# Four token blocks in turn through the chunk inversions, and the second batch of attention logits ahead of the last value products

**Profile.** The page is one execution under the profiler, slowest core; times in us unless marked ns, Lnnn a source line. Parts: engine busy times, 40 slices in busy tenths (PEclk is TensorE's granted clock), DMA queues, the critical chain, the costliest instruction groups (busy, mean ns, idle before and its releaser), DMA issues.

```text
span 2103.5 us, 31665 instructions
## 1 busy us (share of the span) xinstructions
PE 2078.7 (99%) x13097; PEld 1679.5 (80%) x13097; DVE 1027.0 (49%) x1391; ACT 775.4 (37%) x1058; POOL 380.1 (18%) x343
## 2 busy tenths in 40 slices
PE   9999999999999999999999999999999999999999
PEld 7888888877777888888888888887777778888887
DVE  5433333688765643433343433336887655334322
ACT  5222222465555422222232222224755554222211
POOL 1110011105034501001111010121051345111000
PEclk9999999999999999999999999999999999999999
DMA  5222222322120322222222222223212112222222
GB/s 195 86 97 100 95 91 95 123 82 79 55 79 21 103 97 100 100 95 90 98 99 100 100 100 93 93 102 115 81 63 92 41 44 97 100 100 89 94 103 75
DMA packets 30645, 192.40 MB, mean 91 GB/s; under 512 B 3216, under 2 KB 5392, under 8 KB 11984
## 3 DMA queue, kind: packets, MB, share of 16 engines
q1 hardware_dynamic: 30160, 189.80, 26.2%
q10 hardware_dynamic: 384, 1.14, 0.1%
HBM read 188.70 MB, written 2.10 MB: 91 GB/s over the span
## 4 chain that ended last, share of the span: by engine, by line
PE 86%; DVE 8%; ACT 4%; issue 1%; POOL 1%; DMA 0%; SPq 0%; DVEq 0%; ACTq 0%; POOLq 0%
PE psum L989 27%; PE psum L991 26%; PE psum L990 26%; DVE wl L1900 1%; PE psum L1460 1%; PE psum L1445 1%; PE psum L1414 1%; ACT wh L1528 1%; PE psum L1305 1%; PE psum L1302 1%; DVE acc L1983 1%; DVE wrk L1998 1%; DVE XL L1915 1%; DVE m L1996 1%; DVE gkT L2012 0%
## 5 line engine op out<-in xcount | busy, mean ns | idle before, releaser
L989 PE MATMUL psum<-XH,wh 128*128 128x512 f32 x1904 | 755.3, 397 | 10.9 <-DVE wl L1900 3.9
L991 PE MATMUL psum<-XH,wl 128*128 128x512 f32 x1904 | 742.2, 390 | 0.0
L990 PE MATMUL psum<-XL,wh 128*128 128x512 f32 x1904 | 742.1, 390 | 0.0
L989 PEld LDWEIGHTS psum<-XH,wh 128*128 128x128 f32 x1904 | 357.6, 188 | 107.5 <-issue 23.5
L991 PEld LDWEIGHTS psum<-XH,wl 128*128 128x128 f32 x1904 | 357.7, 188 | 75.9
L990 PEld LDWEIGHTS psum<-XL,wh 128*128 128x128 f32 x1904 | 358.0, 188 | 71.3 <-issue 1.0
L1908 DVE TENSOR_TENSOR wl<-raw,wh 128x2048 fp32r<-128x2048 f32 x88 | 201.7, 2292 | 159.4 <-ACT wh L1533 159.4
L989 PE MATMUL psum<-HH,wh 128*128 128x512 f32 x704 | 273.9, 389 | 0.0
L990 PE MATMUL psum<-HL,wh 128*128 128x512 f32 x704 | 273.9, 389 | 0.0
L991 PE MATMUL psum<-HH,wl 128*128 128x512 f32 x704 | 273.9, 389 | 0.0
L1528 ACT ACTIVATE wh<-raw 128x2048 fp32r<-128x2048 f32 (+1 forms) x88 | 161.7, 1837 | 303.6 <-PE psum L991 303.5
(11 more groups left out here) (255 smaller groups left out, 1940.2 us busy)
## 6 DMA issues: line engine op xcount, KB each, us to landing
raw<-weights SPq DMA_DIRECT2D x143, 1024.0 KB, 4.8
raw<-weights SPq DMA_DIRECT2D x32, 896.0 KB, 4.4
xT<-xt SPq DMA_DIRECT2D x4, 512.0 KB, 6.3
memT<-memt SPq DMA_DIRECT2D x2, 1024.0 KB, 4.7
out<-xT SPq DMA_DIRECT2D x8, 256.0 KB, 6.1
stripsA<-strip_table SPq DMA_DIRECT2D x2, 768.0 KB, 6.8
raw<-weights SPq DMA_DIRECT2D x2, 512.0 KB, 6.6
stripsB<-strip_table SPq DMA_DIRECT2D x2, 512.0 KB, 6.9
```

The lines of the kernel that those rows point to most:

```text
L989: pe.matmul(out_ap, a_hi, b_hi, start=first, stop=False)
L990: pe.matmul(out_ap, a_hi, b_lo, start=False, stop=False)
L991: return pe.matmul(out_ap, a_lo, b_hi, start=False, stop=last)
```

**Old kernel.**

| what | value |
|---|---|
| median of three runs | 2107.09 us |
| profiled execution, its own time | 2105.42 us |
| its span | 2103.5 us |
| TensorE busy | 2078.7 us (99%) |
| VectorE busy | 1027.0 us (49%) |
| ScalarE busy | 775.4 us (37%) |
| GpSimd busy | 380.1 us (18%) |
| chain that ended last, share of PE | 86% |

**Computes.**

```python
...
for l in range(DEPTH):
    x = x + 0.5 * swiglu(rms_norm(x, ffn1_norm[l]), ffn1_w_gate[l], ffn1_w_up[l], ffn1_w_down[l])
    h = rms_norm(x, mix_norm[l])
    ...
    out_a = dsa_attention(qa, ka, va, q_idx, ik, w_idx, rel_bias).reshape(B, T, DSA_W)
    out_b = gdn_mixer(gq, gk, gv, gz, ga, gb, gdn_conv[l], gdn_A_log[l], gdn_dt_bias[l], gdn_out_norm[l])
    ...
    out_c = memory_attention(mq, mem_kv, mem_q_norm[l], mem_k_norm[l])
    x = x + jnp.concatenate([out_a, out_b, out_c], axis=-1) @ w_out[l]
    ...
# inside the gated delta rule, for every chunk of 64 tokens and every head:
lower = jnp.where(strict, jnp.einsum('bhncd,bhnsd->bhncs', k_beta, k) * decay, 0.0)
t_mat = jnp.eye(C, dtype=jnp.float32) + lower
u = lax.linalg.triangular_solve(t_mat, v_beta, left_side=True, lower=True, unit_diagonal=True)
w = lax.linalg.triangular_solve(t_mat, k_beta * jnp.exp(g_cum)[..., None],
                                left_side=True, lower=True, unit_diagonal=True)
...
```

**Change tried.** The inversions no longer take blocks 0 and 1 and then 2 and 3, but all four blocks at every level, in three pairs of banks: blocks 0 and 3 share 4/5, the other two take 6/7 and 2/3 in an order that depends on the level. Banks 2/3 also hold the head sums (`hs`), so that these are put behind named levels. The filling of 1.78 behind each of 16 steps becomes 3.6 behind each of 8 levels, and norm factors, weight splits and selection rounds are put by a table. In the slots, the logits of batch 1 (`att 1`) go ahead of the last 9.0 of value products, the copy of the last group goes behind a weight split, the split of weight unit 16 waits for the last read of the unit before and no longer for the group's end, the output rounds of the first bank start with two rounds on one bank and go on to slot 7, and the selection rounds are spread 0, 0, 0, 2, 2, 2, 1, 1.

```diff
-INVERSION = [("rows",), ("decay", 0), ("decay", 1), ("kq", 0), ("kq", 1), ("decay", 2), ("decay", 3), ("kq", 2), ("kq", 3)]
-for _g in range(2):
-    INVERSION += [("t", _g)] + [("n", _g, _j) for _j in range(LEVELS)] + [("w", _g)]
+INVERSION = [[("t", _b) for _b in range(NB)]] + [[("n", _j, _b) for _b in range(NB)] for _j in range(LEVELS)]
+INVERSION += [[("w", _b) for _b in range(NB)]]
+SUMS_BEHIND = {0: 9, 4: 11, 7: 13}
+INVERSION_BANK = {s: (4, 2, 6, 4)[i] if lv in SUMS_BEHIND else (4, 6, 2, 4)[i]
+                  for lv, steps in enumerate(INVERSION) for i, s in enumerate(steps)}
+BEHIND_LEVEL = ((("hs", 9), ("rs", 8), ("rs", 9)),
+                (("ap", 8), ("ap", 9), ("sq", 10)),
+                (),
+                (("sq", 11), ("hi", 13, 0, KD), ("lo", 13, 0, KD // 2)),
+                (("hs", 11), ("rs", 10), ("rs", 11), ("lo", 13, KD // 2, KD)),
+                (("ap", 10), ("ap", 11), ("sq", 12)),
+                (("sq", 13), ("hi", 14, 0, KD), ("lo", 14, 0, KD // 2)),
+                (("hs", 13), ("rs", 12), ("rs", 13), ("lo", 14, KD // 2, KD)))
+ROUNDS_BEHIND = (2, 1, 3, 2, 2, 1, 2, 1)
...
-    spread(FIRST_ROUNDS, 1, range(2, 7), 0)
-    spread(SECOND_ROUNDS, 1, [*late, late[-1]], 1)
-    for slot, part, k0 in ((7, "hi", 0), (8, "lo", 0), (9, "hi", KD // 2), (11, "lo", KD // 2)):
+    first = [2] * 5 + [3] * 5 + [4] * 4 + [5] * 4 + [6] * 4 + [7] * 2
+    second = [8] * 3 + [9] + [s for s in range(10, N_SLOTS - 2) for _ in range(2)] + [N_SLOTS - 2, N_SLOTS - 1]
+    spread(FIRST_ROUNDS, 2, first, 0)
+    spread(SECOND_ROUNDS, 1, second, 1)
+    for slot, part, k0 in ((8, "hi", 0), (9, "lo", 0), (10, "hi", KD // 2), (12, "lo", KD // 2)):
...
+    for steps, events, n in zip(INVERSION, BEHIND_LEVEL, ROUNDS_BEHIND):
+        put(*steps)
+        put(*events)
+        sel(n)
+        pull(3.6, False)
...
-        if p == PAIR_SLOTS[slot][0]:
+        if p == PAIR_SLOTS[slot][0] and slot != 1:
             order.append(("att", slot))
...
         if p == 1:
-            pull(9.0)
-            put(("hi", 16, 0, KD // 2))
-        if p == 2:
-            put(("gsplit", 0), ("hi", 16, KD // 2, KD), ("lo", 16, 0, KD // 2), ("gsplit", 1))
-        if p == 3:
-            put(("hi", 17, 0, KD // 2), ("lo", 16, KD // 2, KD), ("gsplit", 2))
...
+            put(("att", 1))
+            pull(9.0, last=False)
+            put(("hi", 16, 0, KD // 2), ("hi", 16, KD // 2, KD), ("ev", N_GROUPS - 1), ("lo", 16, 0, KD // 2),
+                ("lo", 16, KD // 2, KD), ("gsplit", 0), ("hi", 17, 0, KD // 2), ("gsplit", 1))
...
-            if slot < 8:
-                sel(1)
+            sel((0, 0, 0, 2, 2, 2, 1, 1)[slot] if slot < 8 else 0)
...
+                                if gi == N_GROUPS - 1 and k == V_SPLIT - 1:
+                                    mm.then_inc(S["vh_done"], 1)
...
                             if (r, i) in STARTS and nth_bank in (1, 2):
-                                pe.wait_ge(S["je_done"], JOBS_BEFORE[2])
+                                pe.wait_ge(S["je_done"], JOBS_BEFORE[1] + nth_bank * len(BATCHES[1]))
...
+                        if slot == 3:
+                            weighted_values(0)
                         i = slot
                         if i < N_BATCHES:
...
```

More of the change, by code:

```diff
@@ L127, with emptied, last_on @@
 LEVELS = 6
-INVERSION = [("rows",), ("decay", 0), ("decay", 1), ("kq", 0), ("kq", 1), ("decay", 2), ("decay", 3), ("kq", 2), ("kq", 3)]
-for _g in range(2):
-    INVERSION += [("t", _g)] + [("n", _g, _j) for _j in range(LEVELS)] + [("w", _g)]
-SELECTING = [s for s in INVERSION[:9] if s != ("kq", 2)] + [s for s in INVERSION[9:] if s[0] != "t"]
+SETUP = [("rows",), ("decay", 0), ("decay", 1), ("kq", 0), ("kq", 1), ("decay", 2), ("decay", 3), ("kq", 2), ("kq", 3)]
+INVERSION = [[("t", _b) for _b in range(NB)]] + [[("n", _j, _b) for _b in range(NB)] for _j in range(LEVELS)]
[12 more added lines that the diff above has]
+ROUNDS_BEHIND = (2, 1, 3, 2, 2, 1, 2, 1)
+def emptied(step):
+    level = [s for steps in INVERSION for s in steps]
+    bank, last = INVERSION_BANK[step], None
+    for s in level[:level.index(step)]:
+        if INVERSION_BANK[s] == bank:
+            last = s
+    return last
+def last_on(bank, level):
+    return [s for s in INVERSION[level] if INVERSION_BANK[s] == bank][-1]
 RECURRENCE = [("u",)]
@@ L359, in _order, with pull @@
     debt = 0.0
-    def pull(target):
+    def pull(target, follow=True, last=True):
         nonlocal debt
@@ L375, in pull @@
             debt -= cost
-            if k == KD - 1:
+            if k == KD - 1 and last:
                 order.append(("ev", gi))
+                if not follow and (name, c) != ("dk", 1):
+                    continue
                 for u, last in LAST_OF_UNIT.items():
@@ L387, in pull @@
                                       (3, ("ap", nj - 1)), (4, ("ap", nj))])
-    for i, step in enumerate(INVERSION):
+    for i, step in enumerate(SETUP):
         order.append(step)
-        if step in SELECTING:
+        if step != ("kq", 2):
             sel(1)
[L393 to L396, removed]
+        pull(0.7 if i < 6 else 1.3)
         if i == 0:
             put(("vt", 2), ("vt", 3))
+    for x in [x for _, x in later if x[0] == "lo"]:
+        order.append(x)
+    later.clear()
+    for steps, events, n in zip(INVERSION, BEHIND_LEVEL, ROUNDS_BEHIND):
[3 more added lines that the diff above has]
+        pull(3.6, False)
+    later += [(0, ("ap", 12)), (1, ("ap", 13))]
+    later.sort(key=lambda x: x[0])
     for step in RECURRENCE:
@@ L412, in _order @@
             put(("sum", NB - 1))
-            pull(1.0)
+            pull(1.0 + 0.5 * (fill[0][2] < V_SPLIT - 2))
             put(("out", NB - 1))
+            assert fill[0][2] >= V_SPLIT
         if p == 1:
-            pull(9.0)
-            put(("hi", 16, 0, KD // 2))
-        if p == 2:
-            put(("gsplit", 0), ("hi", 16, KD // 2, KD), ("lo", 16, 0, KD // 2), ("gsplit", 1))
-        if p == 3:
-            put(("hi", 17, 0, KD // 2), ("lo", 16, KD // 2, KD), ("gsplit", 2))
[L422 to L425, removed]
+            put(("att", 1))
+            pull(9.0, last=False)
+            put(("hi", 16, 0, KD // 2), ("hi", 16, KD // 2, KD), ("ev", N_GROUPS - 1), ("lo", 16, 0, KD // 2),
+                ("lo", 16, KD // 2, KD), ("gsplit", 0), ("hi", 17, 0, KD // 2), ("gsplit", 1))
         if p == PAIR_SLOTS[slot][-1]:
+            if slot == 2:
+                put(("gsplit", 2), ("hi", 17, KD // 2, KD), ("lo", 17, 0, KD // 2))
+            elif slot == 3:
+                put(("lo", 17, KD // 2, KD))
             put(*EARLY.get(slot, ()))
-            if slot < 8:
-                sel(1)
+            sel((0, 0, 0, 2, 2, 2, 1, 1)[slot] if slot < 8 else 0)
     put(*TAIL)
@@ L439 @@
 GDN_COUNTS = dict(eg_ps=3, eg_done=3, tg_done=4, el_done=1, qe_done=1, dt_ps=4, dt_done=4, dm_done=4, kn_ps=4,
-                  kn_done=4, kq_ps=4, lt_done=4, start_done=12, n_ps=28, n_done=24, f_done=20, x_done=4, w_ps=4,
+                  kn_done=4, kq_ps=4, lt_done=4, start_done=12, n_ps=28, n_done=24, f_done=20, x_done=4, gc_ps=1, vh_done=1, w_ps=4,
                   w_done=4, vp_ps=8, vn_done=8, es_ps=7, s_ps=7, s_done=7, sd_done=6, o_ps=8, oc_done=4,
@@ L446, in nth @@
 def nth(b, j):
[L448 to L458, removed]
+    return NB * j + b + 1
 def row_half(par, ch, j):
@@ L586 @@
 nq_sq nq_ss nq_r nq_done conv_done silu_done
-v_t v_done gc_ps gc_ready row_ps row_ready
+v_t v_done gc_ready row_ps row_ready
 jl_done jm_done je_done jtr_done jp_even jp_odd jv_done
@@ L888, in gdn @@
                                                ).then_inc(S["start_done"], 1)
-                        elif kind == "n" and at_ == (0, 1):
+                        elif kind == "n" and at_ == (1, 0):
                             pool.wait_ge(S["eg_done"], of("eg_done", 3))
@@ L953, in round_weights @@
                         u = U0 + U_MIX + v
-                        pool.wait_ge(S["pj_done"], LAST_OF_UNIT[U_MIX + v - 2] + 1)
+                        if v == 16:
+                            pool.wait_ge(S["vh_done"], of("vh_done", 1))
+                        else:
+                            pool.wait_ge(S["pj_done"], LAST_OF_UNIT[U_MIX + v - 2] + 1)
                         pool.wait_ge(landed[u % 2], landed_value(u))
@@ L1118, in head_sums @@
                                 pe.wait_ge(S["nq_r"], nj - 1)
-                            if nj == 9:
-                                pe.wait_ge(S["v_done"], NB)
+                            if nj == SUMS_BEHIND[0]:
+                                pe.wait_ge(S["n_done"], of("n_done", last_on(2, 0)[1] + 1))
+                            elif nj == SUMS_BEHIND[4]:
+                                pe.wait_ge(S["n_done"], of("n_done", nth(last_on(2, 4)[2], 4)))
+                            elif nj == SUMS_BEHIND[7]:
+                                pe.wait_ge(S["w_done"], of("w_done", last_on(2, 7)[1] + 1))
```

(168 more changed lines are left out.)

**Forecast.** TensorE, 99% busy, was taken to bound the kernel, so only idle time, clock and changes between kinds of work could move it. Sum: 2107.1 - 5.8 - 3.2 + 1.0 = 2099.1 us, range 2092 to 2106 us.

**Effect.** Run time stayed within half a per cent, up by 0.27%.

The changed kernel takes 2112.57 us (median of eight runs, 2110.83 to 2115.07) against 2107.05 us before (eight runs): a ratio of 1.0027, 95% interval 1.0018 to 1.0037. The forecast was 2099 us. So what follows reads stretches rather than the total.

A forecast was written before the change was run, and what follows sets the result against it.

The forecast's parts named there:

- fewer changes save 3.2 us: Inversions: eight changes fewer each way between filling and small products in each layer, at 0.2 us, save 3.2 us.
- late copies cost about 1 us: Inversions: block 3 needs block 0's bank copied, and VectorE's three selection rounds may delay copies: about 1 us lost.
- VectorE's selection rounds as the danger: Inversions: three selection rounds behind one level may hold up the bank copies on VectorE; about 1 us lost.
- the first slots gain about 5.8 us: First attention slots: about 2 us idle and 1.8 us clock saved in layer 0, about 2 us in layer 1.
- The remaining wait: First attention slots: VectorE's two splits and two `gsplit`s in a row should leave about half a microsecond of waiting.
- The other side: Copies lag about 0.5 us at most levels, 8 us; later slots return the gain: about 2111 us; slower by over 0.2%: 0.09.

**Why the prediction was wrong.**

The change was forecast to bring 2099.1 us and took 2112.57 us, 5.5 us more than before. The main cause of the measured outcome is new waiting of TensorE in the inversions: with their change alone the kernel took 2113.78 us against 2106.96 us, 6.8 us slower, while the change of the slots alone moved it by -0.9 us, less than can be told. Two steps of the forecast failed: the waits in the inversions were put at 1 us, and the later slots were put at nothing.

**Failed: "in the inversions, fewer changes save 3.2 us and late copies cost about 1 us".** The saving is there. In layer 1 the inversions grew by 3.8 us while TensorE's idle time in them grew by 4.8 us (6.30 against 1.50 us), and three more value products, started 0.17 us apart, fall into them (20 instead of 17). 3.8 - 4.8 - 0.5 leaves -1.5 us for eight changes fewer each way, against 1.6 us forecast per layer. The same sum for the two layers of the kernel with the changed inversions alone gives 2.1 and 1.3 us, so the saving is known to about half a microsecond. What was mis-sized is the waiting, 1 us forecast for both layers, 3.8 + 4.8 = 8.6 us measured. It has three parts, 10.7 us together, from which go some 2 us of small waits that the kernel before had in its own inversions and this one has not:

- Late copies, 2.2 us in each layer, at one level (n 3). The forecast named VectorE's selection rounds as the danger, at the level with three of them. The wait came at the level that follows two rounds and a weight split: VectorE stood idle 2.88 us in its queue for ScalarE's half of the split, and the two rounds behind it, some 2.5 us, pushed the next level's masked copies back. With the rounds ahead of the split, in the whole change, the wait was gone and the kernel took 2109.04 us instead of 2112.57 us.
- GpSimd's masks, 1.7 us in each layer, not in the forecast at all. The transpositions of blocks 2 and 3 used to come some 30 us after those of blocks 0 and 1. Now they follow at once, and block 3's wait: GpSimd makes two masks per block, in 1.0 us each, the one that block 3 waits for in 1.97 us, and ends it at 511.11 us, with TensorE ready at 509.5 us.
- Stalls inside a level, 0.9 to 1.1 us each, one in layer 0 and two in layer 1, for which the profile names no releaser. They lie in the last of the four blocks, in runs of small products that are now twice as long.

With half of the filling put between the two pairs of blocks of a level, in the changed inversions alone, the last two went (one stall of 0.56 us stayed), but the kernel still took 2112.54 us against 2106.96 us: the late copies remained, 2.5 us in each layer, and most of the saved changes of work were given back. With the rounds ahead of the split as well, it took 2106.4 us against 2106.11 us before. So these waits, with the clock behind them, are the whole loss as far as can be told. What the stalls come from stays open.

A part of the loss in the profiled execution is clock. Around the late copies of layer 0 the mean granted clock over 45 us (505 to 550 us) is 0.96, where before it is 1.00: 1.8 us of full-clock time. In layer 1 a like wait cost no clock, and the stretch grew as much, with one stall more. In the profile of the changed inversions alone the wait of layer 0 cost no clock either, and that execution, the fastest of seven, still took 2111.02 us, so the clock is not the main part.

**Held in the main, and then lost elsewhere: "the first slots gain about 5.8 us".** With the logits of the second batch ahead of the value products, TensorE's idle time in the first 20 us of slots fell from 2.70 and 4.21 us to 2.16 us in each layer, and the granted clock of layer 0 rose from 0.91 to 1.00, which is 1.8 us. That is 0.5 + 1.8 + 2.1 = 4.4 us. In layer 0 about 2 us of idle time were forecast to go and 0.5 us went: before, a wait of 1.83 us of layer 1 had been only 0.32 us in layer 0, as the half clock had slowed the products ahead of it, so that the clock and the idle time of layer 0 were in part the same loss. For layer 1 the forecast had read 3.44 us, from a window that started 4.2 us ahead of the slots; its 2 us were right. The remaining wait, for the split attention output `XL`, is 1.5 us where half a microsecond was forecast. The step that failed is that the sum has no term for the later slots, which the same edit repacked: the rounds of the output projection were packed so that the first product of weight unit 18 stands in the slot of its own split. TensorE waited 2.88 us there in each layer, and the clock fell behind it, to a mean of 0.86 over 12 us (1.7 us of full-clock time) and 0.79 over 16 us (3.4 us). With that product one slot later, the changed slots alone took 2099.47 us against 2106.11 us before, 6.6 us faster. So a gain of the forecast's size was there, for a kernel that had this one slot otherwise, but not all of it in the first slots: its slots as a whole are 2.9 and 2.8 us shorter than before.

In the profiled execution the clock fell to its lower level, 1.2 of 2.4 GHz, behind a wait of 2.2 us and both waits of 2.9 us, where TensorE had been idle. The Trainium skill, in "TensorE: Matmul & The Clock Gate", section "What's actually happening", says that an idle TensorE is throttled and activity releases it. The trace agrees in kind: 0.86 and 0.79 beside the 2.9 us waits, 1.00 in the same stretches once those were gone. The other wait of 2.2 us, in layer 1, was followed by no fall.

**The other side, as forecast:** copies lagging at most of the levels and the later slots giving back their gain, for 2111 us. The later slots did give the gain back. For the inversions the sum was near by luck: one level lagged by 2.2 us, not most by 0.5 us, and GpSimd and the stalls did the rest. Slower by over 0.2% had been given a chance of 0.09.

**What to carry to other kernels.**

When independent chains are interleaved more closely, follow every engine that feeds them, the off-path one too: a mask of 2.0 us on GpSimd cost nothing when its reader came 26 us later, and 1.7 us when it came at once. In an engine's queue, put work that is ready ahead of work that waits for another engine, above all before a copy that gives a bank back; and put the split of a weight unit at least one slot ahead of its first reader. When a schedule is packed in one place, read the later places that the same edit moved: with the changed slots alone, one slot was the difference between 2106.06 and 2099.47 us.

**What the runs showed that was not expected.**

- A run of four blocks of small products stalls for 0.9 to 1.2 us inside its last block, with no releaser in the profile (once or twice in the inversions of each layer, in every kernel with four blocks back to back), and with two blocks in a run at most once, for 0.6 us. In the changed kernel each of the three stalls began 1.2 to 1.5 us after a packet of the instruction queue (518.17 us for the stall from 519.64 us), but such packets also come every few microseconds without a stall. What the stall is stays open; only that it goes with the length of the run was shown.
- The same 2.88 us wait was followed by a mean granted clock of 0.86 over 12 us in layer 0 and 0.79 over 16 us in layer 1. By those means the clock took back 1.7 us in one case and 3.4 us in the other: more than half of the wait again, and more than the whole of it. With the rounds ahead of the split, the same wait in layer 1 was followed by 0.89 over the same 16 us, so the price is not fixed by the wait.
- VectorE's split of 128x1024 took 2.22 us in slot 9, beside GpSimd's `comb` additions, and 1.20 us in the kernel before, beside `comb` additions too, in both layers. Why it nearly doubled was not tried.
